# Down biases added in the last pair but one instead of before the first, and gate/up biases turned by 128-row matmuls

## What was changed

The down biases get a buffer of their own (`bdown`, 64 rows of it padded with zeros), and the turned combine weights too (`combT`). Iteration 0 has no scatter; iteration 14, the last but one, has a scatter of three terms instead of two. The load of `b_down` moves from the mixer's part of SyncE's program to just ahead of its loop of weight loads, and the memset that it waits for stands behind the wait for `comb_turned`, as `bdown` shares its place with `comb2`. `bgu` is padded to 128 rows, and its turns become matmuls with the identity. A cast in the router (`i4`) is left out. Iteration 0 is taken out of the loops.

```diff
+        bdown = at("bdown", [P, 512], F32, 182 * KB)
+        combT = at("combT", [P, TT, P], F32, 195 * KB + 256)
         comb2 = at("comb2", [P, TT, P], F32, 182 * KB)
...
-        bgu = at("bgu", [E, 2 * FE], F32, 168 * KB)
+        bgu = at("bgu", [P, 2 * FE], F32, 150 * KB)
...
# SyncE
             load(1, 1, 5)
-            sp.wait_ge(ysc_zeroed, 1)
-            for h in range(2):
-                sp.dma_start(ysc[h * SLOTS:h * SLOTS + E, 0, :], b_down[0, :, h * 512:(h + 1) * 512]).then_inc(bdown_loaded, 16)
             sp.wait_ge(half_projected, 1)
             load(1, 2, 6)
             sp.wait_ge(projected, 3)
             load(1, 3, 7)
-            sp.dma_start(bgu[:], b_gu[0]).then_inc(bgu_loaded, 16)
+            sp.dma_start(bgu[0:E, :], b_gu[0]).then_inc(bgu_loaded, 16)
...
+            sp.wait_ge(bdown_zeroed, 1)
+            for h in range(2):
+                sp.dma_start(bdown[h * SLOTS:h * SLOTS + E, :], b_down[0, :, h * 512:(h + 1) * 512]).then_inc(bdown_loaded, 16)
+
             with sp.Fori(0, last_two) as j:
                 iteration(j, 0, False)
...
# GpSimd
-            pool.wait_ge(attended, 2)
-            pool.memset(ysc[:, 0, :], 0.0).then_inc(ysc_zeroed, 1)
             pool.wait_ge(projected, 3)
             pool.memset(comb2[:], 0.0).then_inc(comb2_zeroed, 1)
-            pool.memset(dispT[:, 1, :, :], 0.0).then_inc(dispT_zeroed, 1)
-            pool.wait_ge(scaled, TT)
-            pool.memset(ysc[:, 1, :], 0.0).then_inc(ysc_zeroed, 1)
+            pool.wait_ge(comb2_zeroed, 1)
+            pool.memset(bgu[E:2 * E, :], 0.0).then_inc(bgu_zeroed, 1)
+            pool.wait_ge(bgu_zeroed, 1)
+            pool.memset(bgu[2 * E:P, :], 0.0).then_inc(bgu_zeroed, 1)
+            pool.wait_ge(bgu_zeroed, 2)
+            pool.wait_ge(comb_turned, 1)
+            pool.memset(bdown[:], 0.0).then_inc(bdown_zeroed, 1)
...
# VectorE
-                link(dve.tensor_copy(i4[:, t, :], i8[:, t, 0:K]))
...
-            dve.wait_ge(dispT_zeroed, 1)
-            dve.tensor_copy(dispT[:, 0, :, :], ps[:, 4, 0:T].rearrange("p (t q) -> p t q", t=TT)).then_inc(outputs_ready, 1)
+            dve.tensor_copy(combT[:], ps[:, 4, 0:T].rearrange("p (t q) -> p t q", t=TT)).then_inc(combT_ready, 1)
...
                 swiglu(i * 2, 0)
-                for job in range(4):
-                    add_scattered(i, job)
+                if not isinstance(i, int):
+                    for job in range(4):
+                        add_scattered(i, job)
...
# TensorE
-            def scatter(t):
+            def scatter(t, biases):
                 for h in range(2):
                     rows = slice(h * SLOTS, (h + 1) * SLOTS)
+                    if biases:
+                        mm(ps[:, M[h], :], combT[rows, t, :], bdown[rows, :], stop=False)
                     for a in range(2):
-                        ins = mm(ps[:, M[h], :], dispT[rows, a, t, :], ysc[rows, a, :], start=a == 0, stop=a == 1)
+                        ins = mm(ps[:, M[h], :], dispT[rows, a, t, :], ysc[rows, a, :],
+                                 start=a == 0 and not biases, stop=a == 1)
                     ins.then_inc(scattered, 1)
...
             pe.wait_ge(bgu_loaded, 16)
+            pe.wait_ge(bgu_zeroed, 2)
...
-                    ins = pe.transpose(ps[:, 2, col * E:(col + 1) * E], src, c_("ident", E)[:, 0:E])
+                    ins = mm(ps[:, 2, col * E:(col + 1) * E], src, c_("ident")[:, 0:E], start=col == 0,
+                             stop=col == 2 * DC - 1, shared=True)
             ins.then_inc(bias_turned, 1)
-            pe.wait_ge(bdown_loaded, 32)
-            pe.wait_ge(ysc_zeroed, 2)
-            pe.wait_ge(dispT_zeroed, 1)
             turn_gu(0)
...
                     if k == 1:
-                        pe.wait_ge(outputs_ready, i * 2 + 1)
                         pe.wait_ge(gate_clipped, i * 2 + 1)
                         pe.wait_ge(up_clipped, i * 2 + 1)
-                        scatter(0)
+                    if k == 1 and not first:
+                        pe.wait_ge(outputs_ready, i * 2)
+                        if biases:
+                            pe.wait_ge(bdown_loaded, 32)
+                            pe.wait_ge(combT_ready, 1)
+                        scatter(0, biases)
...
-            with pe.Fori(0, last_two) as j:
+            iteration(0, 0, False, first=True)
+            iteration(0, 1, False)
+            with pe.Fori(1, last_two) as j:
                 iteration(j, 0, False)
                 iteration(j, 1, False)
-            iteration(last_two, 0, False)
+            iteration(last_two, 0, False, biases=True)
             iteration(last_two, 1, True)
```

More of the change, by code:

```diff
@@ L195, in hybrid_layer @@
         i8 = small("i8", [P, TT, 8], U32)
-        i4 = small("i4", [P, TT, K])
         nv1 = small("nv1", [P, TT])
@@ L263, in hybrid_layer @@
             sem("comb_turned"))
-        rounds_ready, ysc_zeroed, dispT_zeroed, comb2_zeroed = (
-            sem("rounds_ready"), sem("ysc_zeroed"), sem("dispT_zeroed"), sem("comb2_zeroed"))
+        rounds_ready, combT_ready, comb2_zeroed = sem("rounds_ready"), sem("combT_ready"), sem("comb2_zeroed")
+        bgu_zeroed, bdown_zeroed = sem("bgu_zeroed"), sem("bdown_zeroed")
         unit_used = sem("unit_used")
@@ L415, in _ @@
             pool.wait_ge(gfin_loaded, 16)
-            pool.wait_ge(added, last_pair * 4 + 6 + TT)
+            pool.wait_ge(added, last_pair * 4 + 2 + TT)
             pool.tensor_tensor(outs[:, 0, :], acc[:, 0, :], gfin[:], ALU.mult).then_inc(out_weighted, 1)
@@ L538, in gu_copy @@
                 act.wait_ge(unit_used, used)
-                if not isinstance(e, int):
+                if not (isinstance(e, int) and e == 0):
                     act.wait_ge(gu_turned, e)
@@ L549, in y_copy @@
                 act.wait_ge(unit_used, used)
-                act.wait_ge(scattered, i * 4 + 4)
+                if not isinstance(i, int):
+                    act.wait_ge(scattered, i * 4)
                 act.activation(ysc[:, half, :], ps[:, Y[half], :], ACT.Copy).then_inc(outputs_ready, 1)
@@ L574, in iteration @@
                     act.activation(ysc[0:SLOTS, 1, :], ps[0:SLOTS, Y[1], :], ACT.Copy).then_inc(outputs_ready, 1)
-            with act.Fori(0, last_pair) as i:
+            iteration(0, False)
+            with act.Fori(1, last_pair) as i:
                 iteration(i, False)
@@ L579, in _ @@
             for t in range(TT):
-                act.wait_ge(added, last_pair * 4 + 6 + TT + 2 * t)
+                act.wait_ge(added, last_pair * 4 + 2 + TT + 2 * t)
                 act.activation(junk3[t][:], acc[:, t, :], ACT.Square, accum_out=ssq[:, t:t + 1]).then_inc(squares, 1)
@@ L732, in top @@
                 link(dve.max_index(i8[:, t, :], v8[:, t, :], lg[:, t, :]))
-                link(dve.tensor_copy(i4[:, t, :], i8[:, t, 0:K]))
                 link(dve.tensor_tensor(onehot[:, t], bc(c_("experts").rearrange("p (a e) -> p a e", a=1), P, K, E),
-                                       bc(i4[:, t, :].rearrange("p (k a) -> p k a", a=1), P, K, E), ALU.is_equal))
+                                       bc(i8[:, t, 0:K].rearrange("p (k a) -> p k a", a=1), P, K, E), ALU.is_equal))
                 dve.tensor_reduce(mask[:, t, :], onehot[:, t].rearrange("p k e -> p e k"), AX.X,
@@ L853, in add_scattered @@
             def add_scattered(i, job):
-                dve.wait_ge(scattered, i * 4 + job + 1)
+                dve.wait_ge(scattered, i * 4 - 4 + (job + 1))
                 part = acc[:, job // 2, (job % 2) * 512:(job % 2 + 1) * 512]
@@ L866, in iteration @@
                 swiglu(i * 2, 0)
-                for job in range(4):
-                    add_scattered(i, job)
+                if not isinstance(i, int):
+                    for job in range(4):
+                        add_scattered(i, job)
                 dve.wait_ge(disp_turned, i + 1)
                 dve.tensor_copy(dispT[:].rearrange("p a t q -> p (a t q)"), ps[:, M[0], :]).then_inc(dispT_ready, 1)
-                mine = dve.snap(pair_of(i) * 2)
+                mine = 0 if isinstance(i, int) else dve.snap(pair_of(i) * 2)
                 if not last:
                     dve.wait_ge(pair_taken, i + 1)
-                    e = dve.snap(pair_of(i + 1) * 2)
+                    e = 2 if isinstance(i, int) else dve.snap(pair_of(i + 1) * 2)
                     build_disp(e)
@@ L884, in iteration @@
                     clip(i * 2 + 2, e)
-            with dve.Fori(0, last_pair) as i:
+            iteration(0, False)
+            with dve.Fori(1, last_pair) as i:
                 iteration(i, False)
@@ L889, in _ @@
             dve.wait_ge(unit_used, (last_pair + 1) * ITER_U)
-            dve.wait_ge(scattered, last_pair * 4 + 4)
+            dve.wait_ge(scattered, last_pair * 4)
             dve.tensor_copy(ysc[SLOTS:P, 1, :], ps[SLOTS:P, Y[1], :]).then_inc(outputs_ready, 1)
             for job in range(4):
-                dve.wait_ge(scattered, last_pair * 4 + job + 5)
```

(31 more changed lines are left out.)

## The program it belongs to

```python
logits = t @ w_router + b_router
top_vals, top_idx = lax.top_k(logits, TOP_K)              # 4 of 32 experts
gates = softmax(top_vals)
combine = sum(one_hot(top_idx, 32) * gates[..., None], axis=1)
for e in range(32):
    gu = t @ w_gu[e] + b_gu[e]                            # (256, 2048)
    gate = minimum(gu[:, :1024], 7.0)
    lin = clip(gu[:, 1024:], -7.0, 7.0)
    act = gate * sigmoid(1.702 * gate) * (lin + 1.0)
    y = act @ w_down[e] + b_down[e]                       # (256, 1024)
    out = out + combine[:, e:e + 1] * y
```

## Baseline

| | |
|---|---|
| median of 3 runs | 1038.89 us (1037.91 to 1041.66) |
| profiled execution | 1037.48 us, span 1034.8 us |
| busy: TensorE / VectorE / ScalarE / GpSimd | 956.8 / 284.8 / 133.7 / 18.2 us |
| moved by DMA | 419.41 MB, mean 405 GB/s |
| chain that ended last | TensorE 53%, DMA 41%, VectorE 4% |

### One profiled run, no edit

The page is one execution under the profiler, slowest core; times in us unless marked ns, Lnnn a source line. Parts: engine busy times, 40 slices in busy tenths (PEclk is TensorE's granted clock), DMA queues, the critical chain, the costliest instruction groups (busy, mean ns, idle before and its releaser), DMA issues.

```text
span 1034.8 us, 12029 instructions
## 1 busy us (share of the span) xinstructions
PE 956.8 (92%) x4841; PEld 427.4 (41%) x4841; DVE 284.8 (28%) x537; ACT 133.7 (13%) x200; POOL 18.2 (2%) x20
## 2 busy tenths in 40 slices
PE   7999999999999989989899999989898999989895
PEld 7988443434343333434243243434343343424331
DVE  6954331222221213122121213113121312213113
ACT  7634001010100000000000000000000000000102
POOL 0500000000000000000000000000000000000000
PEclk9999999999999999999999999999999999999999
DMA  9569899999999999999999999999999999999993
GB/s 359 205 261 396 343 380 415 428 428 430 429 426 429 429 429 428 430 429 426 429 429 429 428 430 429 426 429 429 428 428 430 429 426 429 429 428 428 428 427 146
DMA packets 34489, 419.41 MB, mean 405 GB/s; under 512 B 5300, under 2 KB 5960, under 8 KB 9864
## 3 DMA queue, kind: packets, MB, share of 16 engines
q1 hardware_dynamic: 34432, 419.16, 96.1%
q10 hardware_dynamic: 40, 0.01, 0.0%
HBM read 418.10 MB, written 1.05 MB: 405 GB/s over the span
## 4 chain that ended last, share of the span: by engine, by line
PE 53%; DMA 41%; DVE 4%; issue 1%; ACT 0%; SPq 0%; ACTq 0%; DVEq 0%
PE ps L909 50%; DMA raw<-in_w_down 37%; DMA raw<-in_w_gu 3%; PE ps L1142 2%; DVE woutl L653 1%; DVE xT L750 1%; DMA win<-in_w_in 1%; PE ps L1193 0%; ACT sm L477 0%; PE ps L998 0%; DVE mxs L670 0%; DVE sm L665 0%; PE ps L1166 0%; DVE outs L900 0%; PE ps L1052 0%
## 5 line engine op out<-in xcount | busy, mean ns | idle before, releaser
L909 PE MATMUL ps<-raw,xT 128*64 128x512 f32 x2048 | 459.6, 597 | 23.1 <-DMA raw<-in_w_gu 22.8
L909 PEld LDWEIGHTS ps<-raw,xT 128*64 128x64 f32 x2048 | 140.9, 137 | 322.0 <-issue 265.1
L909 PE MATMUL ps<-raw,actT 128*64 128x512 f32 x1024 | 233.4, 597 | 24.6 <-DMA raw<-in_w_down 24.6
L909 PEld LDWEIGHTS ps<-raw,actT 128*64 128x64 f32 x1024 | 72.2, 136 | 161.2 <-issue 147.4
L840 DVE TENSOR_TENSOR biased<-ps,biasT 128x1024 f32<-128x1024 f32 x32 | 39.2, 1224 | 335.5 <-PE ps L1142 335.5
L541 ACT ACTIVATE gu<-ps 128x1024 f32<-128x1024 f32 x32 | 32.8, 1024 | 527.8 <-PE ps L909 527.8
L857 DVE TENSOR_TENSOR acc<-ps,acc 128x512 f32<-128x512 f32 x64 | 41.2, 686 | 135.4 <-PE ps L909 135.4
L750 DVE TENSOR_TENSOR xT<-ps,gT 128x512 f32<-128x512 f32 x32 | 22.1, 691 | 180.1 <-PE ps L909 180.1
L909 PE MATMUL ps<-ysc,dispT 64*128 64x512 f32 x272 | 67.8, 615 | 0.8 <-DVE ysc L891 0.8
L909 PEld LDWEIGHTS ps<-disp,h 128*128 128x128 f32 x512 | 61.6, 196 | 12.4 <-issue 12.2
L909 PE MATMUL ps<-disp,h 128*128 128x128 f32 x512 | 64.8, 285 | 0.2 <-DVE disp L744 0.2
(11 more groups left out here) (163 smaller groups left out, 428.6 us busy)
## 6 DMA issues: line engine op xcount, KB each, us to landing
raw<-in_w_gu SPq DMA_DIRECT2D x128, 2048.0 KB, 32.6
raw<-in_w_down SPq DMA_DIRECT2D x64, 2048.0 KB, 34.7
win<-in_w_in SPq DMA_DIRECT2D x16, 512.0 KB, 12.5
wout<-in_w_out SPq DMA_DIRECT2D x4, 1024.0 KB, 9.4
acc<-in_x SPq DMA_DIRECT2D x2, 512.0 KB, 3.8
out<-outs SPq DMA_DIRECT2D x2, 512.0 KB, 3.1
gfin<-in_g_final SPq DMA_DIRECT2D x1, 512.0 KB, 9.5
cst<-in_consts SPq DMA_DIRECT2D x1, 402.0 KB, 7.7
```

The lines of the kernel that those rows point to most:

```text
L909: return pe.matmul(out_, lhsT, rhs, start=start, stop=stop, skip_group_check=shared)
```

## Expected

The expert-weight stream was taken to bind: loads starting at 120.3 us, then 46.3 us of stream and 1.5 us to get going, give 168 us instead of 160, 8 us later, so 1046.5 us, range 1043.5 to 1049.5.

## On the chip

The kernel now needs 1.1% more time.

| | before | changed |
|---|---|---|
| median | 1038.4 us (1036.9 to 1041.66, 4 runs) | 1050.22 us (1046.44 to 1051.61, 4 runs) |
| ratio | | 1.0109 (95% interval 1.0084 to 1.0134) |
| profiled execution | 1037.48 us, span 1034.8 us | 1049.17 us, span 1047.3 us |

The change makes the kernel slower.

What follows compares the result with a forecast made beforehand.

Steps and rivals of the forecast that it cites:

- The weight stream sets the end: From 160 to 1000 us the DMA engines are full at 428 GB/s, so the end moves with the weight stream.
- The down-bias load holds up the weight loads behind it: On SyncE, ahead of the weight-load loop, it waits for a GpSimd memset; DMA engines stand still 11.5 us more.
- the start of the first weight load: First load of SyncE's loop leaves at about 120.3 us, after turn, memset and two issues; before, 108.78 us.
- the cast left out of the router: A small cast on the router's path, before 160 us, saves TensorE some 0.4 us.
- Late stream to late end: Bytes moved from 109 to 160 us before are done at 168 us; nothing afterwards takes the 8 us back.
- TensorE's saving of 6 us: Before 160 us: iteration 0's scatter, 1.99 us per two token tiles; cast, 0.4; perhaps 1 after the bias turn.
- the rival in which TensorE's saving shows: Buffered weights keep things moving, TensorE's releases pace the kernel: 6 us saved in full, 1033 us; faster by over 0.5%: 0.06.
- The four matmuls in the last pair but one are free: Four matmuls added in the last pair but one fall where TensorE has slack; no time added.

## Review

### Why the prediction got the cause right and the size too small

**The weight stream sets the end: right.** The prediction said that the expert weights bind from 160 us on, so that only a later or earlier stream moves the end. The stream ran at 428 GB/s from 160 to 1000 us before and after.

**The down-bias load holds up the weight loads behind it: right, and the main cause of the outcome.** SyncE's program has the down-bias load ahead of its loop of weight loads, with a wait for a GpSimd memset that itself waits for the turned combine weights. The first load of the loop left at 123.89 us instead of 108.78, and almost nothing moved from 108 to 124 us. With that load put behind the weight loads of the first two pairs, and nothing else undone, the kernel took 1040.2 us against 1039.46 for the kernel before (ratio 1.001, 0.9994 to 1.0027). A wait for the turned combine weights alone, put into the kernel before, made it slower by 4.9 us. The Trainium skill, "DMA: Bandwidth & Descriptors", section "Anatomy of one DMA — SWDGE (gpsimd) path", says that any semaphore wait happens on the issuing sequencer and that the DMA engines just consume their queues. The trace agrees for these loads, which SyncE issues: TensorE had used the first four units by 121.6 us, no weight load was issued while SyncE stood at the wait, and the next went out 1.2 us after the biases.

**The step that failed: the start of the first weight load, put at 120.3 us and measured at 123.89.** The forecast was 1046.5 us, 8 us above before, with a range up to 1049.5, and 1050.22 us came out, a loss of 11.8. The late start was turned into stream time to give those 8 us. It was put together from the kernel before's own times, with nothing for TensorE coming to the turn later than there, and it was mis-sized by 3.6 us, in three parts.

- 2.8 us: TensorE reached its first expert matmul at 107.65 us instead of 104.86. The clock granted in the first 20 us fell to 1.2 GHz for a while (the bias load that follows the mixer left 1.4 us later), and again between 101 and 104.5 us (the first gather took 3.60 us instead of 2.13). The second spell is not in a second profile of the same code. The first is in both; kernels that share all code of these 20 us with the changed one had it in two profiles of four, and the two profiles of kernels with the old code did not have it. So both spells come and go, but that the change has no part in the first is not shown.
- 0.4 us: the cast left out of the router was counted as saved. VectorE did get it back, but what it shortened runs beside TensorE's first gather, which takes as long as before: in the changed kernel with its down-bias load moved, which had neither spell, the first expert matmul began at 104.94 us, where it had begun at 104.86. That kernel was 0.2 us late at the bias load before it, so at most 0.1 us was gained.
- 0.4 us: the chain from the end of the turn over the memset and two bias loads to the first weight load took 1.9 us, not 1.5.

**Late stream to late end: right in kind, its size not settled.** The prediction had the load 11.5 us later and 3.4 us of that coming back. In the first pair of profiled executions the load left 15.1 us later and the span was 12.5 us longer, so 2.6 us came back; in the second profile of the same code it was 14.2 and 11.6 us, again 2.6. With the wait alone in the kernel before it was 10.8 us, of which 4.4 came back. The medians spread wider. In the first comparison (1050.22 against 1038.4 us) the loss is 11.8 us, so 3.3 came back; in a second one of the same code (1047.59 against 1039.64) it is 8.0 us, and with the wait alone 4.9, so about 6 us of 14.2 and of 10.8 came back. The profiled execution of the kernel before, 1037.48 us, lies 2 us under its medians beside these two (1039.64 and 1039.46), which moves every difference of spans. What is left over was not found.

**The second comparison came out at the forecast by luck in part.** Its loss of 8.0 us is the size that was forecast. But its first weight load left at 122.95 us, 2.7 us after the time that was forecast, and 6.2 us came back instead of 3.4.

**TensorE's saving of 6 us: wrong, and without effect while the loads were held.** The prediction priced the new bias turns at nothing and hoped for 1 us behind them; the savings that it names add up to 5.4 us rather than 6. The turns took 7.57 us instead of 2.10: 16 turns had 16 records of 0.13 us as transposes, and have 32 of 0.24 us as matmuls. The 5.5 us more ate the two scatters of 2 us; and the clock was low for about 10 us (125 to 135) instead of 3 (122 to 125), in the two other profiles with these turns for 6.8. As long as the loads were held this did not show: on one chip the changed kernel with the old turns took 1046.97 us, and with the new 1047.59. With the loads free it cost 3.7 us: 1036.47 us with the old turns and without the padding, 1040.2 with the new. What is then left of the change, the scatter left out above all, made the kernel 3.0 us faster than before (ratio 0.9967, 0.9955 to 0.998), so the rival in which TensorE's saving shows has a true core, in half the size it was given.

**The four matmuls in the last pair but one are free: right for the stream, not isolated.** They cost TensorE 3.6 us. In the changed kernel with its down-bias load moved, each of the two scatters with three terms took 3.74 us (929.66 to 933.40 the first), where one of the pair before took 1.93 (870.91 to 872.84). TensorE waits there for weights by 0.8 to 1.3 us per unit, and from 930 to 980 us the DMA engines moved 428 GB/s in that kernel, in the changed one and in the kernel before. No kernel was run without these matmuls; the one at 1036.47 us has them.

### What to carry to other kernels

Where one engine issues all loads in program order, a small load with a late wait costs as much as the stream behind it loses, here 5 to 12 us for 128 KB. Put it behind loads that are ready, at a place where its own wait has long been met. Before a saving on another engine is counted, ask whether that engine's work frees the buffers of the next load at that moment: the same 5.5 us were worth 0.6 us or 3.7 us. And price the replacement of a cheap instruction from rows of the new kind with the same operands, not from its count in the source: here 16 turns went from 16 records of 0.13 us to 32 of 0.24.

### What the runs showed of the hardware

**A weight load that takes every fourth element was slow at 2.4 GHz.** `bgu` is read as columns 16 bytes apart. The rows of the changed kernel, bias turn (stationary `bgu`) and router (stationary `h2T`, contiguous columns), both with 32 moving columns:

```profile
L915 PEld LDWEIGHTS ps<-cst,bgu 128*128 128x128 f32 x32 | 7.5, 329 | 0.0
...
L915 PEld LDWEIGHTS ps<-wrt,h2T 128*128 128x128 f32 x32 | 3.9, 191 | 0.9 <-ACT h2T L519 0.8
```

One took 329 ns against 191. Transposes show the same order: `gu`, read 16 bytes apart as well, against `sm`, contiguous, in the same kernel:

```profile
L1148 PEld LDWEIGHTS ps<-cst,gu 128*128 128x128 f32 x256 | 34.1, 212 | 28.5 <-issue 26.6 <-DVE xT L755 1.9
...
L1004 PEld LDWEIGHTS ps<-cst,sm 128*128 128x128 f32 x24 | 2.6, 141 | 1.1 <-ACT sm L481 1.0 <-issue 0.2
```

In the kernel before, the transposes of `bgu` had 32 rows and took 211 ns with the same distance between columns, as much as those of `gu` with 128 rows. So these rows show no price for the padding to 128 rows. What is left is the matmul in place of the transpose, and no run has matmuls with 32 rows beside it. The pace of the turn was the same at either clock:

```profile
121.50:125.00 3.50, 3.19 (x15) 3.29 (x15) 0.00 (x0) 1.00 0.29 70
125.50:129.50 4.00, 3.88 (x17) 3.75 (x17) 0.00 (x0) 0.50 0.91 369
```

15 loads in 3.5 us at 2.4 GHz, 17 in 4.0 us at 1.2 GHz: 0.23 to 0.24 us each. A single load of `bgu` took 330 ns in either part. Contiguous loads of the same form did follow the clock: in the first gather of the changed kernel, at 1.2 GHz, they took 331 ns (median of fifteen), in its second, at 2.4 GHz, 196. So at 2.4 GHz the reading of the operand set the pace of the turn, and at 1.2 GHz a load with every fourth element was no slower than a contiguous one. The Trainium skill, "SBUF — State Buffer", section "Door 1: The DMA port swizzle", puts a line of SBUF at 16 bytes and a penalty on each step to a new one, and gives four fp32 values as how far one can stride for free. These rows agree with the penalty and show it at a stride of four already, and where the two differ the rows decide; no run here used another stride in the same matmul.

**Full rows did not keep the clock up.** With 128 rows instead of 32 in each matmul of the turn, the granted clock fell from 1.00 to 0.50 during the turn, at about 125 us, and stayed there into the gate/up matmuls, until about 135 us. TensorE had been busy without a gap from 108 us on.

**Low-clock spells come and go.** The one at 100 us cost 1.5 us (the first gather, 3.60 us instead of 2.13) and was in one of the eight profiles. The one in the first 20 us was in four. The bias load behind the mixer then left 1.4 to 2.0 us later than in the kernel before, and without the spell 0.0 to 1.0 us later. The Trainium skill, "TensorE: Matmul & The Clock Gate", section "What's actually happening", says that how many matmuls run at the low clock differs between runs of one kernel. The trace agrees: the changed kernel's code had two spells before 104 us in one profile and one in the other.
